# A routed mixture-of-experts decoder layer: top four, ranks, slots and the second bias done tile by tile inside the loop of the second norm

### Which function is being tuned?

```python
def decoder_layer(x, c, ...):                       # x (1, 1024, 1024) f32, 32 experts, top 4
    ...
    x = x + gate1 * hybrid_mixer(...)
    h = rms_norm(x, norm2_g) * (1.0 + scale2) + shift2
    x = x + gate2 * moe_ffn(h, ...)

def moe_ffn(h, router_w, router_b, w1, b1, w2, b2):
    logits = xt @ router_w + router_b               # (1024, 32)
    top_logits, top_idx = lax.top_k(logits, TOP_K)
    top_w = jax.nn.softmax(top_logits, axis=-1)
    # every (token, expert) pair gets a slot: expert's start + rank within the expert
    # y_slot = swiglu(x_slot @ w1[e] + b1[e]) @ w2[e] + b2[e], scaled by top_w
    # out = the scaled y of a token's four slots added up
```

### Which lines change?

Top four, one-hot table, rank, slot and scatters of a tile are done inside the loop of the second norm, two or three tiles behind it. A slot's address is now made of expert and rank alone (each expert owns 12 columns of a table with 386 columns instead of 114), so it needs no counts of later tiles; the passes look up the column of their rows in a third row of the pass table. The four scatters of a tile stand on GpSimd behind the power of the tile three later. The second bias is one f32r product of 96 rows (three parts) in place of one of 32 f32 rows, and is done in the same loop. The pass table is made on TensorE instead of by way of DRAM.

```diff
-    NBLK = 2 * (NPASS + 1)
+    PER = -(-SEQ // PASS)
+    NCOL = 2 * PER * E + 2
...
-    slot_d = nc.dram_tensor("slot_d", (P * NBLK, 2), i32, kind="Internal").ap()
-    pass_d = nc.dram_tensor("pass_d", (P, 2), i32, kind="Internal").ap()
+    slot_d = nc.dram_tensor("slot_d", (P * NCOL, 2), i32, kind="Internal").ap()
...
+            eng.wait_ge(s_rc, INIT)
+            eng.dma_start(slot_d.rearrange("(p b) c -> p b c", p=P), init_tab).then_inc(s_tab0, 16)
             for t in range(TT):
+                if t == 2:
+                    eng.wait_ge(s_o, 6 * TT)
+                    for a in range(3):
+                        eng.dma_start(b2r[E * a:E * a + E, :], b2[0]).then_inc(s_b2, 16)
...
-            eng.wait_ge(s_g0, TT)
+            eng.wait_ge(s_rc, ZEROED)
+            eng.dma_start(h2_d[SEQ:SEQ + P, :], zt[:, :]).then_inc(s_pad, 16)
+            eng.dma_start(acc_d[SEQ:SEQ + P, :], zt[:, :]).then_inc(s_pad, 16)
+            eng.dma_start(zero_d.rearrange("(p c) b -> p (c b)", p=P), zt[:, 0:2 * (SEQ + P) // P]).then_inc(s_pad, 16)
+            eng.wait_ge(s_tp2, 2 * TT)
             eng.wait_ge(s_h2d[0], 16 * (TT // 2))
             eng.wait_ge(s_h2d[1], 16 * (TT // 2))
-            eng.wait_ge(s_rc, ZEROED)
...
-            eng.dma_start(slot_d.rearrange("(p b) c -> p b c", p=P), init_tab).then_inc(s_tab0, 16)
-            eng.dma_start(b2s, b2[0]).then_inc(s_b2, 16)
-            eng.wait_ge(s_r, R_PASS)
-            eng.dma_start(pass_d, pcoli).then_inc(s_pt, 16)
-            eng.wait_ge(s_pt, 16)
-            eng.dma_start(pass_tab[0:1, :], pass_d[0:NPASS + 1, :].rearrange("p c -> (p c)").rearrange("(a n) -> a n", a=1))\
-               .then_inc(s_ptl, 16)
             eng.wait_ge(s_scat, 16 * TT * TOPK)
-            eng.dma_start(T[:, 3, 0:2 * NBLK].bitcast(i32).rearrange("p (b c) -> p b c", c=2),
-                          slot_d.rearrange("(p b) c -> p b c", p=P)).then_inc(s_tab, 16)
-            eng.wait_ge(s_ptl, 16)
+            eng.dma_start(tab[:, :, :], slot_d.rearrange("(p b) c -> p b c", p=P)).then_inc(s_tab, 16)
+            eng.wait_ge(s_pt, 1)
...
-            for t in range(TT):
-                pool.wait_ge(s_sq2, t + 1)
-                power(rs[:, t:t + 1], ss[:, t:t + 1], 1.0 / D, s_rp2, 2 * t, 1)
-            pool.wait_ge(s_g0, TT)
-            pool.wait_ge(s_h2d[0], 16 * (TT // 2))
-            pool.wait_ge(s_tp2, 2 * TT)
-            pool.memset(T[:, 1, :], 0.0).then_inc(s_rc, 1)
+            pool.wait_ge(s_yl, KT)
             pool.memset(init_tab[:, :, 1], 0).then_inc(s_rc, 1)
-            pool.iota(init_tab[:, :, 0], pattern=[[0, NBLK]], base=PADROW, channel_multiplier=1).then_inc(s_rc, 1)
+            pool.iota(init_tab[:, :, 0], pattern=[[0, NCOL]], base=PADROW, channel_multiplier=1).then_inc(s_rc, 1)
...
 
-            pool.wait_ge(s_r, R_SLOT)
-            pool.wait_ge(s_tab0, 16)
-            for n in range(TT * TOPK):
-                pool.indirect_dma_start(slot_d, bass.IndirectOffsetOnAxis(ap=loci[:, n:n + 1].bitcast(u32), axis=0),
-                                        pair[:, n, :], None).then_inc(s_scat, 16)
+            def place(t):
+                pool.wait_ge(s_loc, t + 1)
+                if t == 0:
+                    pool.wait_ge(s_tab0, 16)
+                for n in range(TOPK * t, TOPK * t + TOPK):
+                    pool.indirect_dma_start(slot_d, bass.IndirectOffsetOnAxis(ap=loci[:, n:n + 1].bitcast(u32), axis=0),
+                                            pair[:, n, :], None).then_inc(s_scat, 16)
+            for t in range(TT):
+                pool.wait_ge(s_sq2, t + 1)
+                power(rs[:, t:t + 1], ss[:, t:t + 1], 1.0 / D, s_rp2, 2 * t, 1)
+                if t == 0:
+                    pool.wait_ge(s_o, 6 * TT)
+                    pool.memset(zt[:, :], 0.0).then_inc(s_rc, 1)
+                if t >= LAG:
+                    place(t - LAG)
+            for t in range(TT - LAG, TT):
+                place(t)
...
-            pool.wait_ge(s_tabc, 2)
+            pool.wait_ge(s_tab, 16)
             pool.wait_ge(s_pad, 48)
-            pool.tensor_copy(idx_g[:, :], idx_tab[:, 0:2]).then_inc(e_idx, 1)
+            pool.wait_ge(s_b2l, 1)
...
+                            coln = pool.value_load(pass_tab[0:1, 2, ds(p + 1, 1)], min_val=0, max_val=NCOL - 2)
+                            pool.tensor_copy(idx_g[:, :], tab[:, ds(coln, 2), 0].bitcast(u32)).then_inc(e_idx, 1)
...
+            def softmax(t):
+                act.wait_ge(s_dv, t + 1)
+                A(w4[:, t, :], dv[:, t, :], ACT.Exp, accum_out=sm[:, t:t + 1]).then_inc(s_re, 1)
+            def square_x1(t):
+                act.wait_ge(s_x2[t % 2], 16 * (t // 2 + 1))
+                if t:
+                    act.wait_ge(s_sq2, t)
+                A(T[:, 4, :], T[:, t % 2, :], ACT.Square, accum_out=ss[:, t:t + 1]).then_inc(s_sq2, 1)
+            def copy_h2(t):
+                for h in range(2):
+                    act.wait_ge(s_tp2, 2 * t + h + 1)
+                    if h == 0 and t >= 2:
+                        act.wait_ge(s_lgm, t - 1)
+                    A(h2T[t % 2][:, 4 * h:4 * h + 4, :], bk[h][:, :].rearrange("p (k s) -> p k s", s=P),
+                      ACT.Copy).then_inc(s_tc2, 1)
...
+            for t in range(TT + 7):
+                if 0 <= t - 3 < TT:
+                    softmax(t - 3)
+                if t < TT:
+                    square_x1(t)
+                if 0 <= t - 1 < TT:
+                    copy_h2(t - 1)
+                if t == 4:
+                    act.wait_ge(s_b2, 48)
+                    for i in range(2):
+                        act.wait_ge(s_adad[i], 16 * ((len(ADA) - NOW) // 2))
+                    A(b2S[:, :], b2r[:, :], ACT.Copy).then_inc(s_b2h, 1)
+                if 0 <= t - 7 < TT:
+                    b2_out(t - 7)
+                if 0 <= t - 5 < TT:
+                    wd_high(t - 5)
+                if t == TT + 2:
+                    act.wait_ge(s_o, 6 * TT)
+                    for v in range(3):
+                        hi(0, v)
...
+            def h2_tile(t):
                 dve.wait_ge(s_rp2, 2 * t + 2)
                 dve.wait_ge(s_x2[t % 2], 16 * (t // 2 + 1))
                 if t >= 2:
...
                                        ALU.mult, ALU.mult).then_inc(s_g0, 1)
                 dve.wait_ge(s_g0, t + 1)
                 V.tensor_tensor(T[:, 2 + t % 2, :], T[:, 2 + t % 2, :], yT[:, 0, :], ALU.add).then_inc(s_g, 1)
+            def choose(t):
+                oh = OH[:, TOPK * t:TOPK * t + TOPK, :]
+                dve.wait_ge(s_lgm, t + 1)
+                V.tensor_tensor(lg[:, t, :], bk[4 + t % 2][:, 0:E], rb, ALU.add).then_inc(s_lgd, 1)
+                dve.wait_ge(s_lgd, t + 1)
+                link(V.max(v8[:, t, :], lg[:, t, :]))
+                V.tensor_scalar(dv[:, t, :], v8[:, t, 0:TOPK], v8[:, t, 0:1], None, ALU.subtract).then_inc(s_dv, 1)
+                link(V.max_index(i8[:, t, :], v8[:, t, :], lg[:, t, :]))
+                link(V.tensor_copy(i8f[:, t, :], i8[:, t, 0:TOPK]))
+                link(V.tensor_tensor(oh, iotaE.rearrange("p (a e) -> p a e", a=1).to_broadcast([P, TOPK, E]),
+                                     i8f[:, t, :].rearrange("p (n a) -> p n a", a=1).to_broadcast([P, TOPK, E]),
+                                     ALU.is_equal))
+                link(V.tensor_reduce(msk, oh.rearrange("p k e -> p e k"), AX.X, ALU.add))
+                V.tensor_copy(maskb[:, t, :], msk).then_inc(s_mask, 1)
+            def locate(t):
+                n = slice(TOPK * t, TOPK * t + TOPK)
+                oh = OH[:, n, :]
+                dve.wait_ge(s_rank, t + 1)
+                link(V.tensor_tensor(sel[:, 0], oh, bk[7][:, 0:E].rearrange("p (a e) -> p a e", a=1)
+                                     .to_broadcast([P, TOPK, E]), ALU.mult))
+                link(V.tensor_reduce(slf[:, n], sel[:, 0], AX.X, ALU.add))
+                link(V.tensor_copy(sli[:, n], slf[:, n]))
+                link(V.tensor_single_scalar(sixi[:, n], sli[:, n], 6, ALU.logical_shift_right))
+                link(V.tensor_single_scalar(remi[:, n], sli[:, n], HB - 1, ALU.bitwise_and))
...
+                link(V.tensor_scalar(parti[:, n], parti[:, n], 1.0, float(HB * NCOL), ALU.is_equal, ALU.mult))
+                link(V.scalar_tensor_tensor(loci[:, n], remi[:, n], float(NCOL), blki[:, n], ALU.mult, ALU.add))
+                link(V.tensor_tensor(loci[:, n], loci[:, n], parti[:, n], ALU.add))
+                dve.wait_ge(s_re, t + 1)
+                link(V.reciprocal(rsm[:, t:t + 1], sm[:, t:t + 1]))
+                link(V.tensor_scalar(w4[:, t, :], w4[:, t, :], rsm[:, t:t + 1], None, ALU.mult))
+                V.tensor_scalar(pair[:, n, 1].bitcast(f32), w4[:, t, :], 0.5, None, ALU.mult)
+                V.scalar_tensor_tensor(loci[:, n], i8f[:, t, :], float(2 * PER), loci[:, n], ALU.mult, ALU.add)\
+                 .then_inc(s_loc, 1)
                 if t >= 2:
-                    logits(t - 2)
```

(302 more changed lines are left out.)

117 lines of the change are left out of this document (31 added, 86 removed).

### Where does the old version spend its time?

How to read it: one execution, slowest core, us unless ns; L and a number is a source line. 1 busy time by engine, 2 the same in 40 slices (tenths; PEclk the granted TensorE clock), 3 DMA queues, 4 the chain that set the end, 5 groups by cost and what they waited for, 6 DMA issues and landing times. The chain is left out here.

```text
span 2525.4 us, 32797 instructions
## 1 busy us (share of the span) xinstructions
PE 2215.4 (88%) x9500; PEld 1696.9 (67%) x9501; DVE 1801.6 (71%) x1745; ACT 1290.5 (51%) x1220; POOL 473.4 (19%) x365
## 2 busy tenths in 40 slices
PE   5998887876499999999999999999999999999990
PEld 2755445666177777778778778777877777788770
DVE  4544222645187979887887898889779787988895
ACT  2334412212255666655655665666566665555661
POOL 1000000001512122211311321231131232111313
PEclk8998898885599999999999999999999999999995
DMA  7221122326387999887997997899799898977997
GB/s 254 84 67 67 59 84 91 108 97 244 123 288 257 321 305 340 281 295 253 307 350 241 308 333 268 285 338 353 249 302 343 293 327 270 341 242 256 308 356 263
DMA packets 321054, 628.25 MB, mean 249 GB/s; under 512 B 26246, under 2 KB 37510, under 8 KB 321018
## 3 DMA queue, kind: packets, MB, share of 16 engines
q1 hardware_dynamic: 303178, 576.56, 66.2%
q0 software_dynamic: 15520, 47.01, 8.0%
q10 hardware_dynamic: 2320, 4.21, 0.5%
HBM read 586.62 MB, written 41.09 MB: 249 GB/s over the span
## 5 line engine op out<-in xcount | busy, mean ns | idle before, releaser
L1501 DVE TENSOR_TENSOR wlo<-rawB,whi 128x2048 fp32r<-128x2048 f32 x216 | 491.8, 2286 | 142.4 <-ACT whi L1009 142.4
L1501 DVE TENSOR_TENSOR wlo<-rawA,whi 128x2048 fp32r<-128x2048 f32 x219 | 498.8, 2287 | 110.8 <-ACT whi L1009 109.6
L1923 PE MATMUL bank<-whi,xTh 128*128 128x512 f32 x1152 | 461.8, 401 | 18.8 <-issue 10.2
L1009 ACT ACTIVATE whi<-rawB 128x2048 fp32r<-128x2048 f32 x216 | 408.4, 1910 | 123.6 <-ACTq L1063 37.8
L1009 ACT ACTIVATE whi<-rawA 128x2048 fp32r<-128x2048 f32 x219 | 415.3, 1911 | 104.7 <-PE bank L1921 89.3
L1925 PE MATMUL bank<-whi,xTl 128*128 128x512 f32 x1152 | 455.8, 396 | 0.0
L1924 PE MATMUL bank<-wlo,xTh 128*128 128x512 f32 x1152 | 455.4, 395 | 0.0
L428 POOL DMA_INDIRECT acc_d<-y_sb,idx_s x52 | 98.7, 1898 | 1267.1 <-ACT y_sb L1104 1182.1
L1923 PE MATMUL bank<-whi,HTh 128*128 128x512 f32 x576 | 238.6, 414 | 38.0 <-DVE HTl L1587 38.0
L1923 PEld LDWEIGHTS bank<-whi,xTh 128*128 128x128 f32 x1152 | 217.1, 188 | 79.4 <-issue 14.0
L1925 PEld LDWEIGHTS bank<-whi,xTl 128*128 128x128 f32 x1152 | 217.4, 189 | 51.0
(11 more groups left out here) (278 smaller groups left out, 3269.9 us busy)
## 6 DMA issues: line engine op xcount, KB each, us to landing
rawA<-in_expert_w_dram SPq DMA_DIRECT2D x219, 1024.0 KB, 7.9
rawB<-in_expert_w_dram SPq DMA_DIRECT2D x219, 1024.0 KB, 8.4
b1s<-in_expert_b_dram SPq DMA_DIRECT2D x148, 256.0 KB, 8.1
rawA<-in_w_ada_dram SPq DMA_DIRECT2D x24, 1024.0 KB, 6.1
h_d<-T SPq DMA_DIRECT2D x9, 512.0 KB, 2.9
rawA<-in_w_in_dram SPq DMA_DIRECT2D x8, 512.0 KB, 5.9
rawA<-in_w_out_dram SPq DMA_DIRECT2D x4, 1024.0 KB, 5.2
T<-in_x_dram SPq DMA_DIRECT2D x16, 256.0 KB, 2.7
```

Source lines behind the costliest of these rows:

```text
L1009: A(unit_hi(v), src, ACT.Copy).then_inc(e_hi, 1)
L1501: V.tensor_tensor(unit_lo(v), (rawA if v % 6 < 3 else rawB)[:, v % 3, :], unit_hi(v).bitcast(f32), ALU.subtract).then_inc(e_lo, 1)
L1923: mm(dst, ah[:, k0 + k, :], wh, start=first, stop=False)
```

### What were the times without the change?

| | us |
|---|---|
| median of 3 executions | 2528.11 (2526.09 to 2528.16) |
| profiled execution, its own time | 2527.35 |
| its span in the profile | 2525.4 |
| busy: PE / DVE / ACT / POOL | 2215.4 / 1801.6 / 1290.5 / 473.4 |

### What was predicted before the run?

Routing was taken to bound the kernel between the second norm and the first expert product. That product would come at 687 to 690 us, 7 to 10 earlier, the expert loop unchanged: 2520 us, 8 times in 10 between 2507 and 2532.

### What happened to the run time?

Run time stayed within half a per cent, up by 0.22%.

| | before | after |
|---|---|---|
| median of 12 executions, us | 2527.26 (2523.77 to 2531.15) | 2532.39 (2529.59 to 2535.94) |
| profiled execution, its own time, us | 2527.35 | 2531.03 |
| its span, us | 2525.4 | 2529.3 |
| start of the loop of the second norm, us | 561.5 | 557.9 |
| first expert product, us | 696.5 | 704.9 |

The ratio of after to before is 1.0022, with a 95% interval of 1.0013 to 1.0031: the change makes the kernel 5 us slower, where 8 us faster was forecast.

What follows compares the result with a forecast made beforehand.

Steps and rivals of the forecast that it cites:

- A ring of power, norm, slots and four scatters: Second norm's loop, from the fourth tile: norm 2.5 us, slots 4, scatters 5.1 to 5.7, power 1; about 13 us a step.
- The eighth norm near 628 us: Second norm's loop: with the fourth norm beginning at about 576, the eighth begins near 628 us.
- three more steps of 7 us: Behind the eighth norm: three steps of about 7 us without a norm put the last slots at 655 to 657.
- the last scatter at 660 to 663: End of the scatters on GpSimd: the last ends at 660 to 663 us, against 672.9 before.
- the last two bias tiles: After the last slots: with counts and pass table, about 11 us that fit beside the table reading, gather, transposes and start.
- 20 us plus 3 us for reading, 2 more for the larger table: Before the first product: reading, gather, transposes and start stay at 20 us; the 3.4 times larger table adds 2 us.
- The expert loop unchanged: After the first product: hardly touched, two more register reads per pass on GpSimd, which isn't its bound.
- The strongest way to the other side: Second norm's loop: VectorE's work or ScalarE's waits make steps 17 us, four cost 16 us, time 2536; slower 0.14.

### Why was the prediction wrong?

The forecast was 2520 us, within 2507 to 2532, and faster; measured were 2532.4, a ratio of 1.0022 (1.0013 to 1.0031), so slower, by 5 us.

**The main cause.** A subtraction of 0.29 us on VectorE, the low part of the second bias's weights (L1518), stands in front of the slots in every step of the loop from the sixth on. It needs ScalarE's copy into the same buffer; that copy needs the previous bias product, since the buffer is single; and that product stands on TensorE behind the newest tile's transposes (2.0 us) and the router's products (3.5 us), which hang on the norm of the same step. VectorE waited in front of it for 22.4 us in all (6.7, 6.7, 5.3, 1.9 and 1.9 in five steps). With that one subtraction moved behind the choice of the top four the waits fell to 0.6 us and the kernel took 0.9953 (0.9936 to 0.9970) of the time before. With the bias product moved ahead of the transposes on TensorE instead, and VectorE's order left alone, it took 0.9948 (0.9929 to 0.9967). Against the kernel as changed that is 17 and 19 us (1.0022 less 0.9953 or 0.9948, times 2527).

**Point by point.**

- *A ring of power, norm, slots and four scatters, about 13 us a step from the fourth tile on.* Right as long as it was alone: 12.3 and 12.1 us. The next step took 13.5 us: the 0.29 us subtraction stood in front of the slots, and one scatter took 1.97 us instead of 0.96 beside another subtraction. Without the scatters in the ring the first such steps took 9.75 us.
- *The eighth norm near 628 us, from a loop beginning at 561.5; three more steps of 7 us; the last scatter at 660 to 663.* This is the step that failed. It priced VectorE's step by its own instructions and the ring by its four members, and put the second bias inside the loop at nothing; only the last two bias tiles are named, as work that fits "beside" the rest. The step from the seventh norm to the eighth was 19.2 us, the slots of the fifth tile followed 19.2 us after those of the fourth, and the next steps took 11.9, 8.5 and 8.5 us. The last scatter ended 121.9 us after the loop's start where 98.5 to 101.5 were forecast. With the subtraction moved and the wait gone it ended at 100.3, and the eighth norm came 66.2 us after the loop's start where 66.5 was forecast: the rest of the sum stood.
- *From the last scatter to the first product 20 us plus 3 us for reading, 2 more for the larger table.* It took 25.2 us, against 23.6 before. The reading itself (issue to the copy that waits for it) went from 2.0 to 3.3 us. Right to a microsecond.
- *The expert loop unchanged.* Nearly: from the first product to the end of the span it was 1828.9 us before and 1824.4 us in the kernel as changed, see below.
- *The strongest way to the other side: rings of 17 us instead of 13, because VectorE's work delays the scatters or ScalarE's in-order waits add to the ring; then 2536 us.* The right kind of thing, with 0.14 for slower. But that 2536 is near the measured time is luck in part: it put 4 us on each of four rings, while the first three took 12.3, 12.1 and 13.5 us and the loss came in the five steps behind them, where VectorE itself waited for a chain through TensorE and ScalarE. It could be read from the change: written out step by step, ScalarE's list of waits has the single buffer (its copy waits for `2 * t` bias products), and TensorE's has the order: transposes, router's products, bias product.

The Trainium skill says in "Trainium Architecture — The Big Picture", section "What this means for kernel authors", that engines are independent processors, and that a matmul doesn't block a copy on VectorE "unless you put a semaphore between them". The trace agrees: the 6.69 us of VectorE are the wait for such a semaphore, ScalarE's, which itself hangs on TensorE's.

**Where the rest went.** The stretch from the loop's start to the first product grew from 135.0 and 135.5 us (two traces) to 147.1, by 12 us, but the kernel by only 5. In the five traces with the tile-by-tile routing (as changed, and four variants of order) the loop began at 557.0 to 559.4 us, mean 557.9, against 561.5 and 559.4 before; and from the first product to the end they took 1823.9 to 1829.0 us, mean 1825.9, against 1828.9 and 1831.7. Means give 2.6 and 4.4 us back: 11.8 less 7.0 is 4.8, about the measured 5.1. The spreads of single traces (2 to 5 us) are as large as these two differences, so that they are real is likely but not shown, and what would cause them (the tensors' new places in SBUF, the pass table's new form) was not tried. The stretch and the whole time don't go together to the microsecond between variants either: with the subtraction moved the first product came 126.3 us after the loop's start, with the bias product moved 130.9 us, yet the two kernels took 0.9953 and 0.9948 of the time before.

**Taking the scatters out of the ring as well doesn't help.** With all scatters behind the last power and the wait in place, the last scatter ended 9 us earlier after the loop's start, and the kernel took 0.9985 (0.9972 to 0.9997) of the time before. With the wait gone the same move brought nothing (0.9964 against 0.9953, intervals overlapping), for 32 scatters in a row then took 41.4 us behind the last power and ended at the same time after the loop's start, 100.8 us against 100.3.

### What carries over to other kernels?

When work is folded into a loop that several in-order engines share, follow each new wait through all engines to the instruction that it hangs on at last, buffer reuse included, and ask whether that is of the same step; a short instruction that waits for another engine belongs behind the work that others wait for, or its producer ahead of the new tile's work. Work called "beside" the critical path has a cost there as soon as one of its instructions stands in the critical engine's list: here 0.29 us of work, 22 us of wait. An order can be put right on either side of the chain, so look for the cheaper one.

### What did the runs show of the hardware?

A copy of 128x2 indices on GpSimd took 0.18 us where no VectorE instruction ran beside it (in the kernel as changed at 684.50 and 708.06 us). With both the subtraction and the scatters moved it took 2.26 us: it began at 663.56 us beside the third of three VectorE subtractions with both inputs in SBUF (2.29 us each, the three from 659.09 to 665.79) and ended at 665.82, as that one did. The expert loop shows it all along. In the kernel as changed the other 35 copies of indices all began while such a subtraction ran; they took 0.57 to 2.18 us, and each ended 0.04 to 0.06 us after its subtraction. One of them:

```profile
810.43 2.29 DVE L1572 TENSOR_TENSOR wlo<-rawB,whi 128x2048 fp32r<-128x2048 f32 x1 [4.48 <-ACT whi L1022]
...
811.12 1.65 POOL L751 COPY idx_g<-tab 128x2 uint32 x1 [2.12 <-issue]
```

A scatter that began just behind a subtraction of the bias rows (L1537, 1.22 us) took 1.97 us in the kernel as changed, against 0.95 to 1.27 for the other 31:

```profile
609.21 1.22 DVE L1537 TENSOR_TENSOR b2S<-b2r,b2S 32x1024 fp32r<-32x1024 f32 x1
...
609.29 1.97 POOL L702 DMA_INDIRECT slot_d<-yT  x1 [0.30 <-issue]
```

The Trainium skill has a rule for it, in "SBUF — State Buffer", section "Who interferes with whom": a VectorE instruction with two SBUF inputs contends with a GpSimd instruction that reads SBUF, as they share a read interface, and the later one blocks. By that rule the copy is held to the end of the subtraction that began before it; the traces agree, 665.82 against 665.79, and with 35 more copies to 0.06 us. The scatter ended 0.8 us after its subtraction did. With the low part moved behind the choice of the top four the order was the other way round: the scatter began 0.24 us before the same subtraction and took 0.96 us. Both fit the rule; that it is the cause for the scatter was not tried.
